# The end of a recurrent and attention block: order of selection rounds, state, scores and output norm

### Which function is being tuned?

```python
def hgrn2_mix(q, f_logit, i, g, lb, out_gain):
    ...
    o_inter = jnp.einsum('bhck,bhkv->bhcv', qc * jnp.exp(b), S)
    ...
    o = o_inter + jnp.einsum('bhts,bhsv->bhtv', A, vc)
    S = jnp.exp(b_last[:, :, 0, :])[..., None] * S + \
        jnp.einsum('bhck,bhcv->bhkv', kc * jnp.exp(b_last - b), vc)
    ...
    o = rmsnorm(o, out_gain) * jax.nn.silu(g.astype(f32))

def dsa_mix(...):          # one block of queries
    score = jnp.einsum('bqh,bqhs->bqs', iwb, jax.nn.relu(s))
    _, idx = lax.top_k(score, topk)
    ...                    # softmax over the chosen keys, times v

mixed = jnp.concatenate([o_hg, o_sa, o_mem], axis=-1)
x = x + mixed @ w_out[layer]
...                        # then the gated feed-forward
```

### Which lines change?

The last four of the 16 selection rounds of the widest query tile, with its mask, move into attention steps 2 to 5. The weighting of the queries (`mixed(NL + 1)`) moves behind the copies of the key tokens and works in `G_B`. TensorE makes the scores of steps 0 and 1 ahead of the recurrence's output, and VectorE and ScalarE take their maxima and exps ahead of it. The output is multiplied with the gate out of PSUM at step 1, its squares are four activations 512 wide with sums by one reduction at step 6, the power of all 16 means is one call, and the gating by rstd stands at steps 9 to 12. The reload of the residual waits for the state products instead of the output.

```diff
--- before.py
+++ after.py
@@ -286,9 +286,7 @@
         O_S = [sb(ovo, f"odd_k_q_{part}", [P, 4, T], f32r) for part in ("high", "low")]
         ovo.close()
         ovg = ExitStack()
-        sb(ovg, "pairs_before_keys", [P, 8 * T])
-        G_KT = sb(ovg, "hg_key_tokens", [P, 4, 3, P])
-        sb(ovg, "max8_there", [P, 8])
+        sb(ovg, "scores_before_weights", [P, 8 * T + 3 * T + 8])
         G_A = sb(ovg, "hg_weights", [P, 4, 4, P])
         ovg.close()
 
@@ -426,7 +424,7 @@
                 load_block(CH["hg_n"] + R * i, w2, [(0, 1024 + 512 * i, 512)])
             load_block(CH["sec_out"], w["w_out_2"][0], [(0, 0, 512)])
             sp.wait_ge(sem("x_spilled"), 16)
-            sp.wait_ge(sem("hg_out"), 4)
+            sp.wait_ge(sem("hg_kv"), 4)
             sp.dma_start(X[:, :, :], SPILL[:, :, :]).then_inc(sem("x_back"), 16)
             load_block(CH["sec_out"] + R, w["w_out_2"][0], [(0, 512, 512)])
             for i in range(BLOCKS["ffn_in"]):
@@ -643,9 +641,8 @@
             power(RS[:, 0:56], SS[:, 0:56]).then_inc(sem("rstd_sa"), 1)
             split(CH["hg_n"] + R, 1, range(2, R))
             split(CH["hg_n"] + 2 * R, 1)
-            for h in range(4):
-                pool.wait_ge(sem("mean_hgo"), h + 1)
-                power(RS[:, 4 * h:4 * h + 4], SS[:, 4 * h:4 * h + 4]).then_inc(sem("rstd_hgo"), 1)
+            pool.wait_ge(sem("mean_hgo"), 1)
+            power(RS[:, 0:16], SS[:, 0:16]).then_inc(sem("rstd_hgo"), 1)
             split_around_norm("sec_out", "ffn")
             split_ahead("ffn_in")
             split(CH["ffn_out"] + R, 4)
@@ -922,12 +919,9 @@
 
             def hg_exp(e):
 
-                if e <= NL:
-                    act.wait_ge(sem("hg_diff"), e + 1)
-                else:
-                    act.wait_ge(sem("hg_buffer_free"), 1)
-                nc.scalar.activation(G_E[:, e % 2], G_E[:, e % 2] if e <= NL else G_B[:, :, :],
-                                     ACT.Exp).then_inc(sem("hg_exp"), 1)
+                act.wait_ge(sem("hg_diff"), min(e, NL) + 1)
+                buf = G_E[:, e % 2] if e <= NL else G_B[:, :, :]
+                nc.scalar.activation(buf, buf, ACT.Exp).then_inc(sem("hg_exp"), 1)
 
             def beside_sa(n):
 
@@ -944,6 +938,7 @@
                     hg_exp(n - 4)
                 if n == 4:
                     nc.scalar.activation(G_X[:, :, :], G_B[:, :, P - 1::P], ACT.Exp).then_inc(sem("hg_lasts"), 1)
+                    nc.scalar.drain()
                 if n in (5, 7):
                     sa_squares((n - 5) // 2)
 
@@ -961,15 +956,12 @@
                 split_and_take("sa_n", i, S_N[:, :, 512 * i:512 * i + 512], beside_sa, ACT.Identity, "sec")
             for i in range(2):
                 split_and_take("hg_n", i, G_N[:, :, 512 * i:512 * i + 512], beside_hg, (ACT.Identity, ACT.Silu)[i], "sec")
-            for h in range(4):
-
-                act.wait_ge(sem("hg_out"), h + 1)
-                for t in range(NT):
-                    last = nc.scalar.activation(G_F[:, h, P * t:P * t + P], PS[:, 4 + h, P * t:P * t + P],
-                                                ACT.Square, accum_out=SS[:, 4 * h + t:4 * h + t + 1])
-                last.then_inc(sem("hg_squared"), 1)
             for s in range(SEC_FIRST, SEC_FIRST + MEM_UNITS + SA_UNITS + 2):
                 pair_exp(s, SEC_FIRST, SEC_FIRST + MEM_UNITS + SA_UNITS)
+                if s == SEC_FIRST + 1:
+                    for h in range(4):
+                        act.wait_ge(sem("hg_taken"), h + 1)
+                        nc.scalar.activation(G_F[:, h, :], PS[:, 4 + h, :], ACT.Square).then_inc(sem("hg_squared"), 1)
             features("sec_y", G_HG)
             split_around_norm("sec_out", "ffn", G_FFN)
             with act.Fori(0, BLOCKS["ffn_in"]) as i:
@@ -1420,8 +1412,8 @@
 
                 dve.wait_ge(sem("hg_exp"), l + 1)
                 if l >= NL:
-                    side = G_F[:, 4:8, :] if l == NL else G_F[:, 0:4, :]
-                    v.tensor_tensor(G_E[:, l % 2], G_E[:, l % 2], side, ALU.mult).then_inc(sem("hg_mixed"), 1)
+                    buf, side = (G_E[:, l % 2], G_F[:, 4:8, :]) if l == NL else (G_B[:, :, :], G_F[:, 0:4, :])
+                    v.tensor_tensor(buf, buf, side, ALU.mult).then_inc(sem("hg_mixed"), 1)
                     return
                 s = HALVES[l]
                 lo, up = halves(G_E[:, l % 2], s)
@@ -1460,12 +1452,10 @@
                 products(l)
                 if l + 2 <= NL:
                     differences(l + 2)
-                if l == NL - 1:
-                    dve.sem_inc(sem("hg_buffer_free"), 1)
                 if l < 2:
                     top_rounds(1, range(11 + 3 * l, min(14 + 3 * l, 16)))
                 else:
-                    top_rounds(2, range((16 * l - 32) // 5, (16 * l - 16) // 5))
+                    top_rounds(2, range((12 * l - 24) // 5, (12 * l - 12) // 5))
                 if l == 2:
                     dve.wait_ge(sem("sa_squared"), 4)
                     v.tensor_scalar(SS[:, 0:56], SS[:, 0:56], 1.0 / HD, RMS_EPS, ALU.mult, ALU.add).then_inc(
@@ -1477,12 +1467,15 @@
                         four = ap.rearrange("p t (h d) -> p t h d", d=HD)
                         v.tensor_tensor(four, four, RS[:, a:a + t * h].rearrange("p (t h) -> p t h", t=t).unsqueeze(
                             3).to_broadcast((P, t, h, HD)), ALU.mult).then_inc(sem("sa_normed"), 1)
-            mixed(NL + 1)
-            v.drain()
+            def key_tokens(h):
+
+                return G_E[:, 0, h, 0:3 * P].rearrange("p (t d) -> p t d", t=3)
+
             for h in range(4):
                 dve.wait_ge(sem("hg_k_turned"), h + 1)
-                v.tensor_copy(G_KT[:, h], PS[:, 4 + h, 0:3 * P].rearrange("p (t d) -> p t d", t=3)).then_inc(
+                v.tensor_copy(key_tokens(h), PS[:, 4 + h, 0:3 * P].rearrange("p (t d) -> p t d", t=3)).then_inc(
                     sem("hg_kt"), 1)
+            mixed(NL + 1)
             dve.wait_ge(sem("hg_lasts"), 1)
             for h in range(4):
                 dve.wait_ge(sem("hg_kv"), h + 1)
@@ -1494,21 +1487,28 @@
                 last.then_inc(sem("hg_state"), 1)
             wait_group(dve, "hg_n")
 
-            for h in range(5):
+            def hg_take():
+
+                for h in range(4):
+                    dve.wait_ge(sem("hg_out"), h + 1)
+                    v.tensor_tensor(H[:, :, P * h:P * h + P], PS[:, 4 + h, :].rearrange("p (t d) -> p t d", t=4),
+                                    G_N[:, :, 512 + P * h:512 + P * h + P], ALU.mult).then_inc(sem("hg_taken"), 1)
+
+            def hg_mean():
+
+                dve.wait_ge(sem("hg_squared"), 4)
+                v.tensor_reduce(SS[:, 0:16], G_F[:, 0:4, :].rearrange("p h (t d) -> p (h t) d", d=P), AX.X, ALU.add)
+                v.drain()
+                v.tensor_scalar(SS[:, 0:16], SS[:, 0:16], 1.0 / P, RMS_EPS, ALU.mult, ALU.add).then_inc(
+                    sem("mean_hgo"), 1)
+
+            def hg_gate(h):
+
+                if h == 0:
+                    dve.wait_ge(sem("rstd_hgo"), 1)
                 s = slice(P * h, P * h + P)
-                if h < 4:
-                    dve.wait_ge(sem("hg_squared"), h + 1)
-                    cols = slice(4 * h, 4 * h + 4)
-                    v.tensor_scalar(SS[:, cols], SS[:, cols], 1.0 / P, RMS_EPS, ALU.mult, ALU.add).then_inc(
-                        sem("mean_hgo"), 1)
-                    v.tensor_tensor(H[:, :, s], PS[:, 4 + h, :].rearrange("p (t d) -> p t d", t=4),
-                                    G_N[:, :, 512 + P * h:512 + P * h + P], ALU.mult)
-                if h:
-                    s = slice(P * h - P, P * h)
-                    dve.wait_ge(sem("rstd_hgo"), h)
-                    v.drain()
-                    v.tensor_tensor(H[:, :, s], H[:, :, s], RS[:, 4 * h - 4:4 * h].unsqueeze(2).to_broadcast(
-                        (P, NT, P)), ALU.mult).then_inc(sem("hg_gated"), 1)
+                v.tensor_tensor(H[:, :, s], H[:, :, s], RS[:, 4 * h:4 * h + 4].unsqueeze(2).to_broadcast(
+                    (P, NT, P)), ALU.mult).then_inc(sem("hg_gated"), 1)
 
             def sec_pair(p, values):
 
@@ -1518,6 +1518,15 @@
 
             for s in range(SEC_FIRST, SEC_FIRST + MEM_UNITS + SA_UNITS + 4):
                 pair_step(SEC_FIRST, MEM_UNITS + SA_UNITS, s, sec_pair)
+                u = s - SEC_FIRST
+                if u == 1:
+                    hg_take()
+                if 2 <= u < 6:
+                    top_rounds(2, range(10 + u, 11 + u))
+                if u == 6:
+                    hg_mean()
+                if 9 <= u < 13:
+                    hg_gate(u - 9)
             features("sec_y", G_HG)
             residual("sec_out", "ffn", G_FFN)
             spread(4, "ffn")
@@ -2023,20 +2032,23 @@
             for h in range(4):
                 pe.wait_ge(sem("hg_kt"), h + 1)
                 for t in range(3):
```

(33 more changed lines are left out.)

### Where does the old version spend its time?

The page is one execution under the profiler, slowest core; times in us unless marked ns, Lnnn a source line. Parts: engine busy times, 40 slices in busy tenths (PEclk is TensorE's granted clock), DMA queues, the critical chain, the costliest instruction groups (busy, mean ns, idle before and its releaser), DMA issues.

```text
span 1516.6 us, 20230 instructions
## 1 busy us (share of the span) xinstructions
PE 1451.4 (96%) x7601; PEld 1179.8 (78%) x7601; DVE 621.9 (41%) x1156; ACT 586.9 (39%) x1135; POOL 604.1 (40%) x327
## 2 busy tenths in 40 slices
PE   6999999999999899999999898888999999999999
PEld 5787877878778778888886577777788888888887
DVE  1114104722533246666235889994413323323000
ACT  4112232724124346776242355344425334433110
POOL 2763543654346442332343342521044344444441
PEclk9999999999999999999999999996999999999999
DMA  6543521022234310011223231103022332233330
GB/s 190 115 96 98 125 97 51 2 64 83 75 115 130 111 42 30 29 37 57 70 70 127 69 91 56 56 1 111 1 83 84 97 97 90 90 97 97 92 116 28
DMA packets 78400, 120.28 MB, mean 79 GB/s; under 512 B 8448, under 2 KB 41392, under 8 KB 77936
## 3 DMA queue, kind: packets, MB, share of 16 engines
q1 hardware_dynamic: 76096, 114.21, 25.9%
q0 software_dynamic: 2208, 4.98, 1.2%
q10 hardware_dynamic: 16, 0.00, 0.0%
HBM read 114.95 MB, written 4.19 MB: 79 GB/s over the span
## 4 chain that ended last, share of the span: by engine, by line
PE 78%; issue 7%; POOL 4%; DVE 4%; ACT 2%; DVEq 2%; DMA 1%; POOLq 1%; ACTq 0%; SPq 0%
PE psum L1620 19%; PE psum L1622 19%; PE psum L1621 19%; PE psum L1666 6%; PE psum L1652 4%; POOL weight_low L457 3%; PE psum L1632 3%; PE psum L1599 1%; PE psum L1768 1%; PE psum L1967 1%; PE psum L2050 1%; PE psum L1755 1%; DVEq L1355 1%; DVEq L1357 1%; DMA x_tokens<-in_x 1%
## 5 line engine op out<-in xcount | busy, mean ns | idle before, releaser
L457 POOL TENSOR_TENSOR weight_low<-weight_raw,weight_high 128x1024 fp32r<-128x1024 f32 x188 | 457.5, 2437 | 690.1 <-ACT weight_high L666 347.6
L1620 PE MATMUL psum<-act_ring,weight_high 128*128 128x512 f32 x704 | 282.9, 402 | 1.2 <-DVE hg_q_f L1022 0.8
L1622 PE MATMUL psum<-act_ring,weight_low 128*128 128x512 f32 x704 | 279.0, 396 | 0.0
L1621 PE MATMUL psum<-act_ring,weight_high 128*128 128x512 f32 x704 | 278.7, 396 | 0.0
L666 ACT ACTIVATE weight_high<-weight_raw 128x1024 fp32r<-128x1024 f32 x104 | 110.0, 1060 | 388.2 <-PE psum L1622 379.1
L1620 PE MATMUL psum<-weight_high,act_ring 128*128 128x512 f32 x480 | 194.4, 405 | 7.4 <-DVE hg_q_f L1022 4.5
L1622 PE MATMUL psum<-weight_high,act_ring 128*128 128x512 f32 x480 | 190.9, 398 | 0.0
L1621 PE MATMUL psum<-weight_low,act_ring 128*128 128x512 f32 x480 | 190.8, 398 | 0.0
L1620 PEld LDWEIGHTS psum<-act_ring,weight_high 128*128 128x128 f32 x704 | 133.3, 189 | 37.2 <-issue 6.0
L1622 PEld LDWEIGHTS psum<-act_ring,weight_low 128*128 128x128 f32 x704 | 133.2, 189 | 33.6
L1621 PEld LDWEIGHTS psum<-act_ring,weight_high 128*128 128x128 f32 x704 | 133.2, 189 | 31.1
(11 more groups left out here) (330 smaller groups left out, 2195.6 us busy)
## 6 DMA issues: line engine op xcount, KB each, us to landing
weight_raw<-in_w_ffn_in SPq DMA_DIRECT2D x88, 256.0 KB
weight_raw<-in_even_w_in SPq DMA_DIRECT2D x32, 512.0 KB
weight_raw<-in_w_in SPq DMA_DIRECT2D x24, 512.0 KB
weight_raw<-in_w_ffn_out SPq DMA_DIRECT2D x22, 512.0 KB
weight_raw<-in_odd_w_in SPq DMA_DIRECT2D x20, 512.0 KB
weight_raw<-in_even_w_out SPq DMA_DIRECT2D x8, 512.0 KB
weight_raw<-in_odd_w_in SPq DMA_DIRECT2D x16, 256.0 KB
weight_raw<-in_odd_w_out SPq DMA_DIRECT2D x8, 512.0 KB
```

The costliest lines, as they stand in the source:

```text
L457: nc.gpsimd.tensor_tensor(WL[:, r], RAW[:, r], WH[:, r].bitcast(f32), ALU.subtract).then_inc(split_ready, 1)
L1620: mm(bank, hi_l, hi_r, start=start, stop=False, skip_group_check=True)
L1621: mm(bank, hi_l, lo_r, start=False, stop=False, skip_group_check=True)
L1622: return mm(bank, lo_l, hi_r, start=False, stop=stop, skip_group_check=True)
```

### How fast was the old version?

| what | value |
| --- | --- |
| median of 3 runs | 1520.29 us |
| profiled execution, its own time | 1518.5 us |
| its span in the trace | 1516.6 us |
| TensorE busy | 1451.4 us, 96% |
| VectorE busy | 621.9 us, 41% |
| ScalarE busy | 586.9 us, 39% |
| GpSimd busy | 604.1 us, 40% |
| mean granted clock of TensorE | 0.975 |

### What was predicted before the run?

Two halts of TensorE were taken to bound the stretch; earlier starts keep about 11 us, a full clock adds some 7, 18 to 19 in all. Likeliest was a gain near 15 us: 1505 us, range 1499 to 1512.

### Did it help?

Change in run time: -1.3%.

The changed kernel takes 1497.79 us (median of four runs, 1497.66 to 1507.0) against 1519.44 us before (1518.45 to 1520.96): 21.7 us less. The ratio is 0.9872 with a 95% interval of 0.9833 to 0.991; it lies nearer to 1 than that of the two medians (0.9858), because the run of 1507.0 us counts in it. The profiled execution has a span of 1495.9 us and a mean granted clock of 0.986; its 40 slices are 37.4 us each.

A forecast was written before the change was run, and what follows sets the result against it.

The forecast's parts named there:

- Two halts of TensorE bound the stretch: Where the change acts, TensorE waits 5.54 us for the copied key tokens and 3.90 us before the third score step.
- The state products start near 1013 us, and the states end about 4 us earlier: Ahead of the attention steps: products start near 1013 us instead of 1018, and the states end about 4 us earlier.
- The turn of the third step comes about 11.5 us earlier: Third score step: first maxima near 1020.5 us, its turn near 1024.5, about 11.5 us earlier.
- Nothing is gained by the selection rounds that leave their places further ahead: Rounds removed earlier bring nothing: two precede a wait for GpSimd's power, the third lies where TensorE has no gaps.
- At full clock VectorE makes the four steps with a round nearer 3 us: Four score steps: added rounds cost 1.6 us each, hidden at half clock; at full clock steps take nearer 3 us.
- A tail at half clock keeps about 11 us of gain, one at full clock some 7 us more: Rest of the stretch: gain about 11 us at half clock, some 7 us more wholly at full, 18 to 19 in all.
- The clock is open, full is somewhat likelier: After the change, halts become short but many, so the clock was left open, with full somewhat likelier.
- The way to slower: TensorE thinly used, half clock through 16 steps and some 20 us into output projection: near 1524 us; chance of slower 0.03.

### Why was the prediction right, and too small in its gain?

The main cause of the measured 21.7 us is TensorE's clock. The kernel before let TensorE stand still for 3.90 us ahead of the third attention step, after which the granted clock was 0.50 (1.2 GHz of 2.4) for some 33 us; the changed kernel has no halt there and is granted 1.00 throughout. The stretch where the change acts, from the turn of the keys to the end of the attention steps, fell from 76.5 to 54.5 us. With nothing but zero products put into that halt of the old kernel, that stretch fell to 61.3 us, 15.2 of those 22.0 us, though the third step began no earlier, and the kernel took 1502.61 us. With the earlier halt of 5.54 us, ahead of the state products, filled too, it took 58.4 us and the kernel 1500.04 us. Conversely, a halt of 3.83 us put back into the changed kernel, which moved the third step by less than 4 us, brought the clock to 0.50 for some 34 us and the time to 1512.65 us.

- "Two halts of TensorE bound the stretch": right. Both are gone in the changed kernel, and the longest that remains in the stretch is 1.90 us.
- The state products start near 1013 us, and the states end about 4 us earlier: right. The products start 1.3 us into the stretch instead of 7.0. The states end at 1022.6, 10.1 us into it, against 13.7 before: 3.6 us earlier. It would have been more, but the weighting of the queries took 3.51 us in its new place.
- The turn of the third step comes about 11.5 us earlier: right. It was 25.0 us into the stretch and is now 14.2, so 10.9 us earlier. Of this, 2.8 us are the clock's: zero products in both halts, with no order changed, brought the third step forward by as much.
- Nothing is gained by the selection rounds that leave their places further ahead: right. In the four profiles with the old rounds the turn of the keys began at 1008.92 to 1010.98 us, in the four with moved rounds at 1009.83 to 1012.46. VectorE in the changed kernel still waits 1.34 us for GpSimd's power.
- At full clock VectorE makes the four steps with a round nearer 3 us: slightly too slow. They follow each other at 2.4 to 2.9 us in the changed kernel, against 2.06 in the old one with zero products; the next, with the reduction of 2.28 us, takes 3.4. From the third step to the end of the steps, the changed kernel takes 40.9 us and that one 37.3: the moved work gives back 3.7 of the 7.6 us that the earlier start gains over it, and a net 3.9 us remain.
- A tail at half clock keeps about 11 us of gain, one at full clock some 7 us more: the 11 hold within a us, by the estimate below, and the 7 are the term that was mis-sized. The change takes 10.9 us from the stretch ahead of the third step's turn and 11.1 us behind it. So the whole gain at full clock, put at 18 to 19 us, came out at 21.7, and 1497.79 us lies 1.2 us below the range. The two rates that the prediction read, 4.3 matmuls a us at half clock and 7.8 at full, gave more than 7: at 4.3 the 33 us behind the halt hold 142 matmuls, which take 18 us at 7.8. That estimate of 15 us less agrees with the 15.2 us measured with zero products in this halt alone; less the 3.7 us that the moved work gives back, it is near the 11.1.
- The clock is open, full is somewhat likelier: it stayed at 1.00. The 1505 us in the middle were a mean of two cases, and the kernel took neither this time nor that of the half clock. One of the four runs took 1507.0 us at a mean clock of 0.981 against 0.986 in the others. By an estimate, half a per cent of 1500 us is some 15 us at half clock, or 7.5 us lost, near the measured 9.3 us; where in that run the clock fell, no trace shows.
- The way to slower was that thin use of TensorE keeps the half clock into the output projection. It was not seen, even where the halt was put back: there the clock was 0.94 from 1060 to 1070, and 1.00 after.

What the clock is worth and what the order is worth depends on which is changed first. From the old order, zero products in both halts take 18.1 us from the stretch and the new order 3.9 us more. In the new order, the halt put back costs 11.6 us behind the start of the third step; with the clock at half in both orders, the earlier start is worth about 10.4 us, an estimate from these stretches. So the clock's part is 18.1 or 11.6 us of the 22.0, and the larger one by either way.

The two halves of the change do not add up either. With only the last rounds, the mask and the weighting moved behind the key tokens the kernel gained 6.9 us, with only the scores ahead of the output and its norm in the steps 18.4 us, with both 21.7. The first half is worth 6.5 us of the stretch where the long half clock stays, and only 2.9 us (57.4 to 54.5) on top of the second, where TensorE at its full clock waits for VectorE's rounds.

The Trainium skill, "TensorE: Matmul & The Clock Gate", under "What's actually happening", says that the array is gated to half its rate by default and that activity releases it, and its table has two states, 1.2 and 2.4 GHz. The traces agree on the levels: 0.50 and 1.00 in this stretch, and other values only in windows that hold a change. That activity releases the gate is not the whole of it here: TensorE was busy without a gap from 1035 to 1068 in the kernel before, at 0.50 all the time.

### What carries over to other kernels?

Before pricing a halt of TensorE by its own length, look at the granted clock of what follows it: here 3.9 us of idle time cost 15 us more. A cheap test, and here most of the cure, is a few zero products into a free PSUM bank in each halt: it gave 18.8 us, where the change gave 21.7. Then move work out of the halt only for what is left, and remember that work added on VectorE give part of it back once TensorE runs at its full clock, though it was free at half clock here.

### What did the runs show of the hardware?

- Halts of like length were followed by half clock of very different length. After 5.36 to 5.54 us ahead of the state products it was over within about 6 to 7 us. After 3.83 or 3.90 us ahead of the third step it lasted some 31 to 34 us in three kernels (the one before, the one with only the rounds, mask and weighting moved, and the changed one with the halt put back), with TensorE busy all the time. Why, is open: the second halt followed the first by 13 us in the kernel before, but with the first one reduced to 2.97 us in the second of them and 1.91 us in the third it lasted about as long.
- In these three kernels the clock came back at the same place in the work, 1.2 to 1.6 us after the same turn had begun: at 1068.1, 1060.3 and 1061.2 us, behind turns that began at 1066.57, 1059.15 and 1059.71. The first sparse score step 512 wide ends just ahead of each. As the half clock began near the same step in all three, the place in the work and the time since the halt cannot be told apart.
- The clock fell inside the halt in the kernel before (3.0 us after TensorE had stopped) and where the halt was put back (2.9 us). With only the rounds, mask and weighting moved it stood at 1.00 through the whole 3.90 us and fell 1.2 us after TensorE had begun again.
- The length of a half clock differs between executions of the same code: near 570 us, far ahead of the change, it was 3.4 us in the profile of the kernel before and 10.2 us in that of the changed one.
- A TensorE that was busy 84% of 13 us with gaps up to 1.01 us kept 1.00, and so it did after the halts of 1.90 and 2.97 us.
- The same mask took 2.54 us before and 0.43 us after. Before, it ran beside GpSimd's split of a weight; after, GpSimd was idle. The weighting of the queries went the other way, from 2.28 us alone to 3.51 us beside that split. These are GpSimd's split and the weighting in the kernel before, then the split in the changed kernel, beside which the weighting of 1014.85 ran:

```profile
1012.38 2.34 POOL L457 TENSOR_TENSOR weight_low<-weight_raw,weight_high 128x1024 fp32r<-128x1024 f32 x1 [6.82 <-ACT weight_high L739]
...
1014.92 2.28 DVE L1424 TENSOR_TENSOR hg_decay<-hg_decay,hg_q_f 128x2048 f32<-128x2048 f32 x1
```

```profile
1013.85 2.36 POOL L455 TENSOR_TENSOR weight_low<-weight_raw,weight_high 128x1024 fp32r<-128x1024 f32 x1 [6.82 <-ACT weight_high L736]
```

The Trainium skill, "GPSIMD Engine Reference", under "Specifications", says that GpSimd's interfaces to SBUF are shared with VectorE and that the two contend where a VectorE instruction runs in a two-port mode or has two inputs in SBUF. The trace agrees for the weighting, which has two inputs in SBUF and took 1.2 us longer beside the split. The mask has one, and the trace does not show in which mode it ran; it took 2.1 us longer beside the split. Both lost nearly the whole time that they overlapped with GpSimd: the mask 2.1 of 2.3 us, the weighting 1.2 of 1.4 us.
